# Gate half chunks ahead of the scores in a differential-attention loop

## What was changed

The matmuls of a half chunk go from behind ("da", n) to in front of it in the list; its drain stays directly behind ("da", n). The weight split that follows some iterations now stands behind the drain. The assignment of half chunks to iterations (at_half) is the same.

```diff
         for n in range(-1, NI + 2):
+            if n in at_half:
+                half(at_half[n], 3)
             STEPS.append(("da", n))
+            if n in at_half:
+                drain(at_half[n])
             if n in at_da:
                 split(*at_da[n])
-            if n in at_half:
-                half(at_half[n], 3)
-                drain(at_half[n])
             if n == 19:
                 STEPS.append(("pf", 0, 0, 0))
```

## The computation

```python
def block(qblk):
    s = jnp.einsum('bqhmd,bkhmd->bhmqk', qblk, k, preferred_element_type=jnp.float32) * scale
    p = jax.nn.softmax(s, axis=-1)
    a = p[:, :, 0] - lam * p[:, :, 1]
    return jnp.einsum('bhqk,bkhe->bqhe', a.astype(v.dtype), v)
...
hq, hff, hfb, hi, hg, dq, dk, dv, gl = jnp.split(h @ w_in, split_at, axis=-1)
...
g = jax.nn.sigmoid((gl + b_gate).astype(jnp.float32)).astype(h.dtype)
```

## The kernel as it stood

| what | value |
|---|---|
| time, median of 3 (lowest to highest) | 1448.29 us (1447.49 to 1449.85) |
| profiled execution | 1448.14 us, span 1446.3 us |
| granted TensorE clock, mean | 0.955 |
| TensorE busy | 1324.1 us (92%) |
| VectorE, ScalarE busy | 1000.6 us (69%), 702.2 us (49%) |
| scores of query tile 0 of the loop start (L1677) | 214.32 us |
| scores of query tile 19 start (L1679) | 358.44 us |
| TensorE waits for the norm (L1757 <- L1202), 195 to 390 us | 21.1 us, 10 times |
| drains (L1024) in the loop, times of one | 22, 527 ns |

### One profiled run, no edit

The page is one execution under the profiler, slowest core; times in us unless marked ns, Lnnn a source line. Parts: engine busy times, 40 slices in busy tenths (PEclk is TensorE's granted clock), DMA queues, the critical chain, the costliest instruction groups (busy, mean ns, idle before and its releaser), DMA issues.

```text
span 1446.3 us, 18122 instructions
## 1 busy us (share of the span) xinstructions
PE 1324.1 (92%) x6820; PEld 981.0 (68%) x6820; DVE 1000.6 (69%) x986; ACT 702.2 (49%) x676; POOL 300.6 (21%) x193
## 2 busy tenths in 40 slices
PE   7788998889999999879999869999999999999994
PEld 1577887778889978876968536666666666666663
DVE  1766114544279889853535768999998999999993
ACT  1322224444345445334230137766666666666671
POOL 0022001111000000000000001145444445452422
PEclk9899999989999999779999879999999999999997
DMA  9412311111222222117252459999999999999992
GB/s 351 156 60 67 121 45 53 52 34 53 87 78 77 64 81 91 40 64 270 88 185 109 188 216 372 341 379 363 371 376 357 377 369 372 375 363 363 378 350 53
DMA packets 111841, 296.05 MB, mean 205 GB/s; under 512 B 7076, under 2 KB 33060, under 8 KB 111784
## 3 DMA queue, kind: packets, MB, share of 16 engines
q1 hardware_dynamic: 108264, 284.25, 53.9%
q0 software_dynamic: 3520, 11.01, 3.3%
HBM read 278.47 MB, written 16.78 MB: 204 GB/s over the span
## 4 chain that ended last, share of the span: by engine, by line
PE 45%; DVE 9%; issue 4%; ACT 3%; DMA 1%; POOL 0%; DVEq 0%; ACTq 0%; POOLq 0%
PE ps L1630 12%; PE ps L1631 12%; PE ps L1632 12%; DVE w_lo L1557 3%; PE ps L1696 3%; PE ps L1806 2%; ACT w_hi L1081 2%; DVE arena L1573 1%; DVE arena L1563 1%; DVE arena L1561 1%; PE ps L1921 1%; PE ps L1938 1%; DMA arena<-xn_rows,arena 1%; DVE act_lo L1568 0%; PE ps L1888 0%
## 5 line engine op out<-in xcount | busy, mean ns | idle before, releaser
L1557 DVE TENSOR_TENSOR w_lo<-arena,w_hi 128x2048 fp32r<-128x2048 f32 x192 | 435.3, 2287 | 65.2 <-ACT w_hi L1081 50.0
L1630 PE MATMUL ps<-w_hi,act_hi 128*80 128x512 f32 (+1 forms) x1048 | 419.9, 401 | 29.6 <-DVE w_lo L1557 14.8
L1631 PE MATMUL ps<-w_lo,act_hi 128*80 128x512 f32 (+1 forms) x1048 | 414.6, 396 | 0.0
L1632 PE MATMUL ps<-w_hi,act_lo 128*80 128x512 f32 (+1 forms) x1048 | 413.3, 394 | 0.0
L1081 ACT ACTIVATE w_hi<-arena 128x2048 fp32r<-128x2048 f32 x180 | 343.4, 1915 | 141.9 <-PE ps L1632 141.9
L1630 PEld LDWEIGHTS ps<-w_hi,act_hi 128*80 128x80 f32 (+1 forms) x1048 | 168.8, 161 | 117.3 <-DVE w_lo L1557 29.6
L1632 PEld LDWEIGHTS ps<-w_hi,act_lo 128*80 128x80 f32 (+1 forms) x1048 | 168.6, 161 | 75.6 <-issue 0.9
L1631 PEld LDWEIGHTS ps<-w_lo,act_hi 128*80 128x80 f32 (+1 forms) x1048 | 169.0, 161 | 68.7 <-issue 0.7
L1630 PE MATMUL ps<-act_hi,w_hi 128*128 128x320 f32 x576 | 186.4, 324 | 2.2 <-DVE arena L1391 0.8
L1631 PE MATMUL ps<-act_lo,w_hi 128*128 128x320 f32 x576 | 181.2, 315 | 0.0
L1632 PE MATMUL ps<-act_hi,w_lo 128*128 128x320 f32 x576 | 181.1, 314 | 0.0
(11 more groups left out here) (197 smaller groups left out, 1323.1 us busy)
## 6 DMA issues: line engine op xcount, KB each, us to landing
arena<-in_w_exp_gate_dram SPq DMA_DIRECT2D x64, 1024.0 KB, 8.7
arena<-in_w_exp_up_dram SPq DMA_DIRECT2D x64, 1024.0 KB, 7.3
arena<-in_w_exp_down_dram SPq DMA_DIRECT2D x64, 1024.0 KB, 7.1
arena<-in_w_mod_dram SPq DMA_DIRECT2D x24, 1024.0 KB, 5.3
arena<-in_w_in_dram SPq DMA_DIRECT2D x18, 1024.0 KB, 5.3
arena<-in_w_in_dram SPq DMA_DIRECT2D x12, 512.0 KB, 5.7
gl_raw<-arena SPq DMA_DIRECT2D x32, 160.0 KB, 1.8
arena<-gl_raw SPq DMA_DIRECT2D x8, 640.0 KB, 10.8
```

The source lines that it names most:

```text
L1557: v.tensor_tensor(Wl[sl], eraw[slot], Wh[sl].bitcast(F32), ALU.subtract).then_inc(s_el, 1)
L1630: t.matmul(out, sh, mh, start=start, stop=False)
L1631: t.matmul(out, sh, ml, start=False, stop=False)
L1632: return t.matmul(out, sl, mh, start=False, stop=stop)
```

## Timing with the edit

The edit cost 5.3% of the run time.

| | before | after |
|---|---|---|
| median (lowest to highest) | 1447.89 us (1446.0 to 1449.85, 4 runs) | 1523.46 us (1523.18 to 1526.88, 4 runs) |
| ratio to before, 95% interval | | 1.0527 [1.0507, 1.0548] |
| span of the profiled execution | 1446.3 us | 1521.4 us |
| granted TensorE clock, mean | 0.955 | 0.936 |

The change makes the kernel 75.6 us slower.

The account below looks back on a forecast made before the run. The prediction took TensorE as nearly full in the attention loop, with halves now coming after ScalarE's chain. Plus 46 us of waiting and likeliest 20 to 25 us of slower clock led to 1516 us, between 1488 and 1542.

Parts of the forecast that it names:

- the prediction's first step: Attention loop: TensorE's alternation stays, but each half waits for a drain behind ScalarE's whole iteration, a chain of 5.34 us.
- The waiting: Attention loop: periods of about 10.5 us, nineteen making 190 us against 144.1 before, so plus 46 us.
- The clock: Half chunks after idle gaps run slower: 0 to 1.6 us more per period, up to 30 us, likeliest 20 to 25.
- Gaps of over 3 us in every period: TensorE in the attention loop: idle gaps of over 3 us would come every period, after 3.06 us seen once before.
- The two ends of the loop: The first half now ahead of the first scores and the missing one after the last were said to cancel.
- The rival: Drain done in time, half fills TensorE's norm waits (21.1 us in the loop): 1427 us; faster given 0.02.

## Review

### Why the prediction was right

**The main cause of the measured outcome** is that the drain of a half chunk stands behind the whole attention iteration on ScalarE, while the next half needs the same PSUM bank. TensorE waits for it 20 times, 65.6 us together, against 0.7 us before, and in the traces the slower clock behind these waits adds 24.2 us of busy time. Moving nothing but the drain behind the next iteration, with the halves left in their old place, took 1524.67 us in one execution; with half and drain both in front the time was 1449.65 us, against 1447.16 us for the kernel before beside both. This was the prediction's first step: the alternation on TensorE stays, and the halves come after the chain of scores, maxima, exponentials and drain instead of beside it. It held, and the forecast of 1516 us, between 1488 and 1542, lies 7.5 us below the measured 1523.46. The Trainium skill, "PSUM — Partial Sum Buffer", section "PSUM bank collisions raise a hardware error", says that two engines must not be on one bank (in the same partitions) at once, hence a half can't begin in a bank that is being drained. The trace agrees in so far as the half starts 0.15 us behind the drain's end; no run here overlapped them, and a second bank for the halves wasn't tried.

**The waiting, forecast at plus 46 us.** The prediction built a turn of 10.5 us at full clock from one old iteration (5.34 us from the scores' end to the drain's end, 3.70 for the half, 1.35 for the scores) and 190 us for the loop's 19 turns. Those three parts were right: in a full turn of the trace after they are 5.34, 3.69 (at full speed) and 1.36 us. The count of short turns was not. The prediction took off 3 us for three turns with a tile of 128 keys, and there are four (tiles 0, 5, 10 and 15; 6.55, 7.79, 8.10 and 7.79 us from scores to scores), so its own sum should have been 187 us. The trace after gives nearly that. From a half's first matmul to the next scores it takes 3.69 us at full speed, 70.1 us for 19 of them, and it took 98.8 us. Without these 28.7 us the loop would have lasted 214.8 - 28.7 = 186.1 us, which is an estimate from this one trace. A turn at full speed and one of the slowest, in the kernel after:

```profile
332.79 0.38 PE L1631 MATMUL ps<-act_hi,w_hi 128*128 128x320 f32 x1 [1.65 <-ACT arena L1025]
...
336.47 1.14 PE L1680 MATMUL ps<-arena 64*128 64x512 f32 x4
...
367.98 0.60 PE L1631 MATMUL ps<-act_hi,w_hi 128*128 128x320 f32 x1 [3.52 <-ACT arena L1025]
...
374.45 1.14 PE L1680 MATMUL ps<-arena 64*128 64x512 f32 x4
```

TensorE's idle time grew by 46.5 us, but the plus 46 meant something else: a loop at full clock less the 144.1 us before, and by the trace that is 186.1 - 144.1 = 42.0 us. Moving the drain 1.2 us forward inside the iteration took the time to 1495.88 us and the waits to 45.9 us, which confirms what sets their length.

**The clock, forecast at 0 to 30 us, likeliest 20 to 25.** Against full speed the slow halves cost the 28.7 us above, within the range and above its likeliest part. In the loop TensorE's busy time grew by 24.2 us over before for the same 822 records, at a clock of 0.83 against 0.93. Filling the waits with 330 matmuls that nobody reads brought the clock to 0.98, the loop to 193.3 us (with some tenths of a us in each turn for the matmuls themselves) and the kernel to 1506.5 us. So the mechanism was right. The size was an estimate from one old iteration that ran slower behind an idle stretch of 3.06 us, and its spread over the turns was off: the prediction allowed up to 1.6 us in each, but four turns lost nothing, nine lost 1.3 to 1.6 us and six lost about 2.5 to 2.8 us. The loop's sum of about 190 + 22 = 212 us lies so near the measured 214.8 partly by luck, since the waiting was put some 4 us too high and the clock, at 22, some 7 us too low.

**Gaps of over 3 us in every period.** Not in every one: of the 19 waits ahead of the last scores, four were of 2.38, 1.64, 1.65 and 1.65 us, where the scores just made are those of a tile of 128 keys. After each of these the half ran at full speed from the start.

**The two ends of the loop, said to cancel: this step missed.** The prediction gave nothing for the half now ahead of the first scores and the one missing after the last. The first scores start 1.7 us later. In all four traces with a half ahead of them they start at 216.05 to 216.90 us, in the two without at 213.43 and 214.32. At the other end the missing half left room that TensorE partly spent waiting: behind the last scores 4.16 us for a norm, 1.35 us for the split of weights and 1.21 us for a drain, where before it waited 0.63 and 2.14 us for norms and 0.68 us for a drain. From the last scores to the next stage it takes 489.7 - 430.85 = 58.9 us after, against 415.9 - 358.44 = 57.5 before, so 1.4 us longer, though one half less lies there. The next stage's first matmuls, before and after (their first and last start, in us):

```profile
L1806 PE MATMUL ps<-arena x560: 218/275/476, 415.9 to 633.8; 128*128 128x64 f32 x187
```

```profile
L1807 PE MATMUL ps<-arena x560: 218/275/476, 489.7 to 708.4; 128*128 128x64 f32 x187
```

The ends make 3.1 us. The other 1.3 us of the span's growth lie in later stages; the runs of the kernel before alone differ by more (1446.0 to 1449.85 us), and what they are stays open. With the drain in front as well the ends didn't cancel either: the loop was as short as before, yet the next stage started 2.7 us later than before. Of the distance of 7.5 us between forecast and result some 3 us are these ends and some 3 us the loop.

**The rival,** a drain that is done in time, so that the half merely fills the waits for the norm and 1427 us result, didn't come true for the change. Nor did it when drain and half were both in front: TensorE still waited 22.5 us for the norm. Moving the half one place up leaves the same sequence on TensorE between iterations, so those waits have nothing new in them.

### What to carry to other kernels

When matmuls are moved in a software-pipelined loop, follow the release of their PSUM bank, not the matmuls: with a single bank the consumer's slot in its own queue decides when the next group may start, and it belongs ahead of everything in that queue that depends on what TensorE does next. Here the drain's slot alone, behind or ahead of one iteration with the half in front both times, made 1523.46 against 1449.65 us. A wait of a few us in every turn is to be priced twice, once as idle time and once as the slower work behind it; here the second was half as large as the first. Moving the drain up by 1.2 us within the iteration was already worth 27.6 us of the 75.6 lost, in 20 turns. A second bank for the halves wasn't tried.

### What the runs showed of the hardware that was not expected

Idle time in total is a poor guide to the clock. Before, TensorE was idle for 18.3 of 144.1 us in the loop and the granted clock was 0.93; in the changed kernel with 330 extra matmuls in its waits it was idle for 193.33 - 164.76 = 28.6 of 193.3 us, a larger share, and the clock was 0.98. Before, the waits were few and up to 5.0 us long; with the extra matmuls more of them were short (15 of them made 21.9 us), and the longest in the loop took 2.7 us. Yet the length of one wait doesn't tell what follows. With the drain moved up behind the exponentials the loop's clock was 0.90, and there one wait of 2.76 us was followed by groups of three matmuls 0.80 us apart, while another of 2.76 us left the half at full speed (331.45 - 327.76 = 3.69 us to the next scores). What decides between the two isn't shown.
